# Splitting the experts' gate and up weights by matrix instead of by row half

**Profile.** One profiled execution on the slowest core, in us unless ns is written; L12 is line 12 of the kernel. 1 busy time (PEld: TensorE's weight loads), 2 busy tenths in 40 slices (PEclk: granted clock), 3 DMA queues, 4 the chain that ended last, 5 costly groups with the idle time before them and its releaser, 6 DMA issues.

```text
span 1191.5 us, 14850 instructions
## 1 busy us (share of the span) xinstructions
PE 1124.7 (94%) x5387; PEld 890.5 (75%) x5387; DVE 854.2 (72%) x978; ACT 760.5 (64%) x903; POOL 280.2 (24%) x175
## 2 busy tenths in 40 slices
PE   5999999999999999996699999999999999999997
PEld 4787778888888888885577777777777777777575
DVE  7589741333422533447899999999999999999774
ACT  6434752123322422326399999999999999999755
POOL 1021000000000401100144555443544434533100
PEclk9999999999999999998699999999999999999998
DMA  9102213323332243434699999999999999999521
GB/s 360 47 1 78 64 36 106 106 78 99 106 102 76 71 151 115 157 136 169 244 380 391 412 397 416 393 405 409 395 404 391 392 395 397 390 392 373 182 108 53
DMA packets 89271, 279.32 MB, mean 234 GB/s; under 512 B 16400, under 2 KB 50192, under 8 KB 63504
## 3 DMA queue, kind: packets, MB, share of 16 engines
q1 hardware_dynamic: 63840, 202.39, 45.2%
q10 hardware_dynamic: 15888, 67.98, 14.1%
q0 software_dynamic: 9504, 8.42, 2.1%
HBM read 283.46 MB, written 21.50 MB: 256 GB/s over the span
## 4 chain that ended last, share of the span: by engine, by line
PE 64%; DMA 18%; DVE 10%; ACT 4%; issue 3%; SPq 0%; ACTq 0%; POOLq 0%; DVEq 0%
DMA gu<-in_w_e_up_dram 16%; PE bank L1690 12%; PE bank L1691 12%; PE bank L1692 12%; PE bank L2019 5%; DVE gu_lo L1534 5%; PE bank L2023 4%; PE rows_bank L1690 3%; PE rows_bank L1691 3%; PE rows_bank L1692 3%; ACT gu_hi L944 3%; PE bank L1821 1%; PE rows_bank L1795 1%; PE rows_bank L2011 1%; DVE xs L1547 1%
## 5 line engine op out<-in xcount | busy, mean ns | idle before, releaser
L1534 DVE TENSOR_TENSOR gu_lo<-gu,gu_hi 128x2048 fp32r<-128x2048 f32 x130 | 291.9, 2287 | 12.4 <-ACT gu_hi L944 11.0
L944 ACT ACTIVATE gu_hi<-gu 128x2048 fp32r<-128x2048 f32 x130 | 241.6, 1909 | 17.3 <-DMA gu<-in_w_e_up_dram 16.5
L1274 DVE TENSOR_TENSOR unit_lo<-unit_raw,unit_hi 128x2048 fp32r<-128x2048 f32 (+1 forms) x36 | 80.3, 2231 | 146.2 <-ACT unit_hi L835 146.1
L2019 PE MATMUL bank<-gu_hi,xs 128*128 128x512 f32 x520 | 137.9, 407 | 19.2 <-DVE xs L1547 18.3
L1540 DVE TENSOR_TENSOR dn_lo<-dn,dn_hi 128x2048 fp32r<-128x2048 f32 x65 | 148.2, 2281 | 1.0 <-ACT dn_hi L967 1.0
L835 ACT ACTIVATE unit_hi<-unit_raw 128x2048 fp32r<-128x2048 f32 (+1 forms) x36 | 65.5, 1820 | 127.7 <-PE bank L1692 106.9
L2023 PE MATMUL bank<-gu_lo,xs 128*128 128x512 f32 x520 | 129.0, 390 | 0.0
L2019 PEld LDWEIGHTS bank<-gu_hi,xs 128*128 128x128 f32 x520 | 93.6, 190 | 41.9 <-issue 19.5
L967 ACT ACTIVATE dn_hi<-dn 128x2048 fp32r<-128x2048 f32 x65 | 124.4, 1914 | 0.0
L619 POOL DMA_INDIRECT y_rows<-ysb,idx_y x33 | 56.8, 1720 | 257.5 <-ACT ysb L979 257.5
L2023 PEld LDWEIGHTS bank<-gu_lo,xs 128*128 128x128 f32 x520 | 97.6, 188 | 21.1
(11 more groups left out here) (430 smaller groups left out, 2272.6 us busy)
## 6 DMA issues: line engine op xcount, KB each, us to landing
gu<-in_w_e_gate_dram SPq DMA_DIRECT2D x65, 1024.0 KB, 8.1
gu<-in_w_e_up_dram SPq DMA_DIRECT2D x65, 1024.0 KB, 20.9
dn<-in_w_e_down_dram ACTq DMA_DIRECT2D x60, 1024.0 KB, 9.4
unit_raw<-in_w_in_dram SPq DMA_DIRECT2D x20, 1024.0 KB, 5.0
unit_raw<-in_w_gproj_dram SPq DMA_DIRECT2D x8, 768.0 KB, 4.4
dn<-in_w_e_down_dram SPq DMA_DIRECT2D x5, 1024.0 KB, 12.7
unit_raw<-in_w_mla_o_dram SPq DMA_DIRECT2D x4, 1024.0 KB, 4.7
unit_raw<-in_w_out_dram SPq DMA_DIRECT2D x4, 1024.0 KB, 4.9
```

Source lines behind the costliest of these rows:

```text
L944: act.activation(gu_hi[b][:, :, c].rearrange("p r k n -> p r (k n)"), gu[u][:, :, c].rearrange("p r k n -> p r (k n)"), ACT.Copy).then_inc ...
L1274: dve.tensor_tensor(unit_view(unit_lo[n % 2], n), unit_view(unit_raw[n % 3], n), unit_view(unit_hi[n % 2], n).bitcast(F32), ALU.subtract). ...
L1534: dve.tensor_tensor(*(m[:, :, c].rearrange("p r k n -> p r (k n)") for m in (gu_lo[u], gu[u])), gu_hi[u % 2][:, :, c].rearrange("p r k n - ...
L2019: pe.matmul(bank[GB[b]][:], xs2[b][:, k], gu_hi[b][:, :, k], start=(k == 0), stop=False)
```

**Timings so far.**

| what | before |
|---|---|
| median of 3 runs | 1191.78 us (1189.93 to 1197.3) |
| the profiled execution | 1193.59 us, span 1191.5 us |
| TensorE busy | 1124.7 us, 94% of the span |
| VectorE busy | 854.2 us, 72% |
| ScalarE busy | 760.5 us, 64% |
| mean DMA rate over the span | 234 GB/s |
| mean DMA rate, 600 to 1080 us | 397 GB/s |

**Task.**

```python
def moe_dispatch(xf, expert_ids, weights, w_gate, w_up, w_down):
    ...
    # w_gate, w_up: (64, 1024, 256); w_down: (64, 256, 1024), all float32
    def expert_block(args):
        xb, e = args
        hdn = jax.nn.silu(xb @ w_gate[e]) * (xb @ w_up[e])
        return hdn @ w_down[e]
    ...
```

**Modification.** Before, one operation split row chunks 0 to 3 of gate and of up together, and the next chunks 4 to 7 of both; both transfers raised one semaphore by 16 each, and ScalarE waited for 32. Now one operation splits the whole of gate and the next the whole of up. Each transfer raises a semaphore of its own, and each ScalarE operation waits for its own. The four up semaphores are earlier ones used again, so their counts start from a base. On TensorE, the products with low halves wait for both VectorE operations; before, the first four waited for the first one alone.

```diff
-        gu_in = [sem(f"gu_in{i}") for i in range(NBUF)]
+        gate_in = [sem(f"gate_in{i}") for i in range(NBUF)]
+
+        up_in = [piece_in[4], unit_in[0], unit_in[1], unit_in[2]]
...
+        UP_BASE = [16] + [16 * len(range(i, N_UNITS, 3)) for i in range(3)]
...
             def load_gate_up(e, u):
                 for r in range(2):
-                    sp.dma_start(gu[u][:, r].rearrange("p k n -> p (k n)"), matrix(e, r)).then_inc(gu_in[u], 16)
+                    sp.dma_start(gu[u][:, r].rearrange("p k n -> p (k n)"), matrix(e, r)).then_inc((gate_in, up_in)[r][u], 16)
...
-            def gate_up_top(u, b, kh):
-                c = slice(HK * kh, HK * (kh + 1))
-                act.activation(gu_hi[b][:, :, c].rearrange("p r k n -> p r (k n)"),
-                               gu[u][:, :, c].rearrange("p r k n -> p r (k n)"), ACT.Copy).then_inc(gu_top, 1)
+            def gate_up_top(u, b, r, loads):
+                if r == 0:
+                    act.wait_ge(gate_in[u], loads)
+                else:
+                    act.wait_ge(up_in[u], UP_BASE[u] + loads)
+                act.activation(gu_hi[b][:, r], gu[u][:, r], ACT.Copy).then_inc(gu_top, 1)
...
-                    act.wait_ge(gu_in[nu], iu * 32 + 32)
-                    for kh in range(2):
-                        gate_up_top(nu, nu % 2, kh)
+                    for r in range(2):
+                        gate_up_top(nu, nu % 2, r, iu * 16 + 16)
...
-            def gate_up_rest(e, u, kh):
-                c = slice(HK * kh, HK * (kh + 1))
-                dve.wait_ge(gu_top, e * 2 + (kh + 1))
-                dve.tensor_tensor(*(m[:, :, c].rearrange("p r k n -> p r (k n)") for m in (gu_lo[u], gu[u])),
-                                  gu_hi[u % 2][:, :, c].rearrange("p r k n -> p r (k n)").bitcast(F32), ALU.subtract)\
+            def gate_up_rest(e, u, r):
+                dve.wait_ge(gu_top, e * 2 + (r + 1))
+                dve.tensor_tensor(gu_lo[u][:, r], gu[u][:, r], gu_hi[u % 2][:, r].bitcast(F32), ALU.subtract)\
                     .then_inc(gu_rest, 1)
...
+                pe.wait_ge(gu_rest, e * 2 + 2)
                 for k in range(ND):
-                    if k % HK == 0:
-                        pe.wait_ge(gu_rest, e * 2 + (k // HK + 1))
                     ins = pe.matmul(bank[GB[b]][:], xs2[b][:, k], gu_lo[u][:, :, k], start=False, stop=(k == ND - 1))
```

More of the change, by code:

```diff
@@ L950, in _ @@
             for u in range(2):
-                act.wait_ge(gu_in[u], 32)
-                for kh in range(2):
-                    gate_up_top(u, u, kh)
+                for r in range(2):
+                    gate_up_top(u, u, r, 16)
             def rows_top(b, pairs):
@@ L1029, in _ @@
                     n = j + NE
-                    act.wait_ge(gu_in[0], j * 32 + (32 * NE // NBUF + 32))
-                    for kh in range(2):
-                        gate_up_top(0, 0, kh)
+                    for r in range(2):
+                        gate_up_top(0, 0, r, j * 16 + (16 * NE // NBUF + 16))
                     rows_top(0, j + NPX)
@@ L1567, in expert_step @@
                 if n != NS - 1:
-                    for kh in range(2):
-                        gate_up_rest(e + 1, nu, kh)
+                    for r in range(2):
+                        gate_up_rest(e + 1, nu, r)
                     rows_rest(e + 1, nu % 2)
@@ L1609, in _ @@
                     n = j + NE
-                    for kh in range(2):
-                        gate_up_rest(n, 0, kh)
+                    for r in range(2):
+                        gate_up_rest(n, 0, r)
                     rows_rest(n, 0)
```

**Effect.** The edit hardly moved the run time (-0.28%).

| what | before | after |
|---|---|---|
| median of 12 runs each | 1193.49 us | 1190.53 us |
| ratio after / before | | 0.9972, 95% interval 0.9959 to 0.9985 |
| profiled span | 1191.5 us | 1190.7 us |

The change saves 0.28%, about 3.3 us by the ratio. The interval excludes no change, and it excludes 1%.

A forecast was written before the change was run, and what follows sets the result against it. VectorE was taken to bound the expert loop early and the weight stream later. From 1191.8 us, 1.9 us at the end of the last starved stretch and perhaps 1 us elsewhere (2.9) gave about 1189 us, between 1182 and 1195.

The forecast's parts named there:

- What limits the loop: Expert loop: VectorE sets the early pace (99.23 us of 100 busy), the weight stream the later one (392 GB/s, VectorE 95.78).
- What the change moves: ScalarE's gate and up operations: sizes and times (1909 and 2287 ns) stay; the first starts on the gate transfer alone.
- How early gate lands: Gate transfer: its 8.1 us median may understate the landing; it should lead up by some microseconds, enough for one ScalarE operation.
- Why so little: ScalarE's idle time before gate and up: at most 17.3 us could go, mostly returning as a longer wait for up.
- where the gain lies: Expert loop: about 1.9 us saved at the end of the last starved stretch, perhaps 1 us elsewhere.
- The term at the end: End of the last starved stretch: about one ScalarE operation, 1.9 us, stays saved.
- a stream busy without a gap sends its bytes no earlier: Weight stream in the expert loop: sooner consumption brings no earlier bytes, so idle time mostly returns as waits for up.
- Loads released earlier: Expert loop: collisions with gathers and down transfers cost some 60 experts 0.1 us each, about 1198 us; no separate chance given.
- Should the stream have room: Some 400 us of the loop: VectorE's missing 4 us per 100 return, towards 1176 us; faster by over 1% had 0.07.

**Why the prediction was right.**

**What limits the loop.** The prediction said that VectorE sets the early pace of the expert loop and the weight stream the later one. With half of the down bytes taken away, and every operation kept at its size, the kernel before fell from 1192.47 to 1183.16 us and ScalarE's idle time before the gate and up operations from 17.3 to 1.0 us. VectorE then worked 99.17 us of 100 between 900 and 1000 us, against 95.78 with all bytes. TensorE is about as full there (98.94 us), but it is TensorE that waits for VectorE, 3.9 us from 600 to 1080 us, while no wait of VectorE for TensorE shows. So bytes hold the loop up late, and without their wait VectorE sets the pace.

**What the change moves.** The prediction said that operations keep their size and cost, and that the first of them now needs the gate transfer alone. This early start, while up is still under way, is the main cause of the gain, and it is shown: with one wait put back, so that the gate operation also waits for up, the kernel took 1193.77 us, ratio to the kernel before 1.0008 (0.9993 to 1.0023). With up issued first, so that gate lands last, it took 1193.71 us, ratio 1.0002. The change itself has 0.9972 (0.9959 to 0.9985). Both kernels keep the contiguous operations, the new semaphores and TensorE's single wait, so these bring nothing that shows. TensorE's idle time ahead of the low products is 0.0 us after the change.

**How early gate lands.** The prediction mistrusted the gate median of 8.1 us before, since gate and up counted on one semaphore, and expected a lead of some microseconds. With a semaphore each, the medians are 17.3 us for gate and 21.1 for up: a lead of 3.8 us, twice the 1.91 us of one ScalarE operation. It is the count and not a slower transfer: where gate also waits for up, so that the kernel takes the time of the one before, gate has 15.6 us and up 20.6. The Trainium skill (DMA: Bandwidth & Descriptors, section Why a DMA increments its semaphore by 16 and not by 1) says that with two DMAs in flight on one semaphore, early increments of the later one can fill the count of the earlier. The trace agrees: with the semaphores apart, 8.1 us for gate became 17.3, while up stayed near 21.

**Why so little.** The prediction put the most that could go at 17.3 us of idle time and let most of it come back as a longer wait for up. It fell by 3.6 us, to 13.7, in the first trace of the changed kernel and to 10.0 in the second. Waits for up between 600 and 1080 us became fewer (31 before, 17 and 12 after) and the longest of them longer (1.2 us before, 2.1 and 1.5 after). When the byte stream is hardly ever late, the change is worth nothing: with halved down loads the two kernels take 1183.16 and 1183.12 us.

**The step that failed: where the gain lies.** The sum was 1.9 us at the end of the last starved stretch and 1 us elsewhere, 2.9 in all; about 3.3 were measured. That the totals lie so close is luck, since both terms were wrong. Counted are gate loads issued after 560 us, one for each expert; each goes out when TensorE has done the product of expert e-4, whose buffer it takes (not e-3, as the description of the kernel before has it), so their distance is the pace of the loop. From the 3rd to the 50th, all issued before 990 us, the changed kernel needs 378.80 and 378.88 us in two traces. The kernel before needs 383.50, and the two kernels with the early start undone 383.94 and 383.61. So some 4.7 us, not 1, are won in the middle of the loop, since starving begins later: between 800 and 900 us VectorE works 98.96 us of 100 instead of 96.33. Ten loads from the 30th on take 80.01 and 79.86 us after the change and 83.07 before; with halved down loads the kernel before takes 79.85. The next ten take 83.05 and 83.29 us after and 83.54 before. So the change puts the slow pace off by about ten experts and hardly alters it.

The term at the end hardly shows. Behind the 60th load, where the last late landing of the kernel before lies, the profiled spans have 121.8 us before and 120.8 and 121.1 after, and 121.3 in both kernels with the early start undone: under 1 us instead of 1.9. The prediction's sentence that a stream busy without a gap sends its bytes no earlier failed in part: at a DMA share of about 1.00 the rate between 800 and 900 us rose from 403 to 410 GB/s. A share of 1.00 was taken for a limit on the rate that it did not prove. Why the rate is higher there is not shown.

From the 50th to the 60th load the first trace gives 3.0 of these 4.7 us back, where an up transfer landed 25.9 us after its issue. The second trace gives nothing back there: 82.1 us for these ten loads, against 83.6 before. How much the middle gains and the end returns on average was not measured apart; only the total was.

**The two ways to another outcome.** Loads released earlier were to collide and cost 0.1 us for each expert. Neither trace of the changed kernel shows it: the 57 loads from the 3rd to the 60th took 465.38 and 461.00 us, against 467.06 before. Should the stream have room, VectorE's missing time was to come back and save about 16 us. A small part of it came: from 600 to 1080 us VectorE works 465.66 us before and 468.03 and 471.29 after.

**What to carry to other kernels.**

When several transfers feed one pair of operations, cut the operations along the transfers, each with a semaphore of its own, and let the one that is needed first be issued first: the work after the last landing shrinks by one operation at no cost in instructions. Before expecting much of it, take bytes away while the operations keep their size: the time that this saves (9.3 us here) is about what hiding late transfers could win here, and the change won about a third of it. A landing time of a transfer that shares its semaphore with another is not to be trusted, and a DMA share of 1.00 alone does not show that the rate can't rise.

**What the runs showed of the hardware.**

The DMA engines moved 397 GB/s from 600 to 1080 us on this one core before the change, most of it expert weights. The Trainium skill (DMA: Bandwidth & Descriptors, section Specifications) gives about 358 GB/s as the HBM limit of one NeuronCore, worked out as half of a stack's 716 GB/s. This core ran alone, and its 397 GB/s stand above that half; for a core alone the measurement decides.

A higher rate goes with the faster pace: in the changed kernel it is 410 GB/s between 800 and 900 us, where VectorE is full, and 398 between 900 and 1000 us, where it starves, at a share of 1.01 and 1.00. What sets the pace of about 8.3 us for an expert late in the loop (83.6 us for ten loads before, 82.1 in the second trace after) stays open.

TensorE's granted clock fell once in a stretch that kept it over nine tenths busy (75.56 us of the 80 from 1000 to 1080 us). In the first trace after the change, TensorE's timeline at the late landing (in brackets the idle time ahead):

```profile
1054.47 2.11 PE L2019 MATMUL bank<-gu_hi,xs 128*128 128x512 f32 x8 [0.55 <-DVE xs L1547]
...
1061.65 1.16 PE L2030 MATMUL bank<-fold,gs 128*128 128x64 f32 x8 [0.49 <-ACT gs L966]
1064.17 2.98 PE L2019 MATMUL bank<-gu_hi,xs 128*128 128x512 f32 x8 [1.37 <-DVE xs L1547]
```

After idle times of 0.49 and 1.37 us, eight high products took 2.98 us instead of 2.11. The granted clock over 1060 to 1070 us was 0.83 of full speed in the mean, so it spent part of this stretch on the lower of its levels, 1.2 GHz. So this late transfer was followed by a loss beyond the wait itself, 0.87 us on these eight products. That the idle times brought the fall about is not shown: in the second trace TensorE was idle for 0.99 and 1.08 us ahead of the same products, at 1042 and 1052 us, and the clock stayed at 1.00.
